# Mean subtraction moved to GpSimd, table fetches ahead of waits, and three changes of order in a two-layer conv/pooling/FFN trunk

**Profiler page.** One profiled execution on the slowest core, in us unless ns is written; L12 is line 12 of the kernel. 1 busy time (PEld: TensorE's weight loads), 2 busy tenths in 40 slices (PEclk: granted clock), 3 DMA queues, 4 the chain that ended last, 5 costly groups with the idle time before them and its releaser, 6 DMA issues.

```text
span 1456.3 us, 23798 instructions; the slowest of 8 cores (1441.8 to 1456.3 us)
## 1 busy us (share of the span) xinstructions
PE 1297.5 (89%) x8312; PEld 725.3 (50%) x8312; DVE 776.8 (53%) x1255; ACT 517.8 (36%) x918; POOL 40.0 (3%) x73
## 2 busy tenths in 40 slices
PE   1689798577999999999999989789999999999995
PEld 0245565333545555555555455455555555555552
DVE  1257354365866554344445566686544444444677
ACT  1253367557554321011111556786211111111433
POOL 0000000000000000000000000000000000000000
PEclk9799899688999999999999998899999999999998
DMA  7872776682000402946430004042240401200213
GB/s 141 183 166 36 137 136 113 109 162 40 1 1 1 88 1 43 164 93 93 89 68 19 0 7 82 1 88 47 42 88 1 66 0 26 42 1 1 44 48 141
DMA packets 58193, 94.86 MB, mean 65 GB/s; under 512 B 20448, under 2 KB 50272, under 8 KB 51168
## 3 DMA queue, kind: packets, MB, share of 16 engines
q0 software_dynamic: 17104, 67.69, 27.7%
q1 hardware_dynamic: 40976, 25.65, 7.1%
HBM read 144.11 MB, written 8.39 MB: 105 GB/s over the span
## 4 chain that ended last, share of the span: by engine, by line
PE 65%; DVE 10%; DMA 9%; issue 6%; ACT 5%; SPq 3%; DVEq 0%; ACTq 0%; POOL 0%; POOLq 0%
PE ps L783 18%; PE ps L794 18%; PE ps L809 17%; DMA sb<-adaw 4%; DMA sb<-x 3%; DMA sb<-sb 3%; PE ps L722 3%; DVE sb L1169 2%; PE ps L769 2%; SPq L527 2%; DVE sb L1083 1%; PE ps L755 1%; PE ps L741 1%; PE ps L738 1%; PE ps L823 1%
## 5 line engine op out<-in xcount | busy, mean ns | idle before, releaser
L1169 DVE SCALAR_TENSOR_TENSOR sb<-ps,sb 128x416 f32<-128x416 f32 (+2 forms) x560 | 347.4, 638 | 33.2 <-PE ps L769 9.9
L783 PE MATMUL ps<-sb 128*128 128x416 bf16 (+2 forms) x1760 | 355.4, 343 | 6.4 <-ACT sb L947 4.8
L809 PE MATMUL ps<-sb 128*128 128x416 bf16 (+2 forms) x1760 | 347.0, 336 | 9.3 <-DVE sb L1169 4.7
L794 PE MATMUL ps<-sb 128*128 128x416 bf16 (+2 forms) x1760 | 352.1, 341 | 0.0
L1163 DVE TENSOR_TENSOR sb<-ps,sb 128x416 bf16<-128x416 f32 (+2 forms) x220 | 128.5, 584 | 408.1 <-PE ps L794 372.5
L979 ACT ACTIVATE sb<-ps 128x416 f32<-128x416 f32 (+2 forms) x220 | 112.1, 510 | 566.9 <-PE ps L783 566.3
L783 PEld LDWEIGHTS ps<-sb 128*128 128x128 bf16 x1760 | 168.9, 97 | 149.0 <-issue 12.6
L794 PEld LDWEIGHTS ps<-sb 128*128 128x128 bf16 x1760 | 168.9, 96 | 144.6 <-issue 3.0
L809 PEld LDWEIGHTS ps<-sb 128*128 128x128 bf16 x1760 | 168.6, 97 | 144.7 <-issue 15.9
L902 ACT ACTIVATE sb<-sb 128x416 bf16<-128x416 f32 (+5 forms) x240 | 120.1, 537 | 108.6 <-DVE sb L1169 50.3
L947 ACT ACTIVATE sb<-sb 128x416 bf16<-128x416 f32 (+2 forms) x120 | 85.8, 729 | 52.8 <-DVE sb L1097 52.8
(11 more groups left out here) (66 smaller groups left out, 711.8 us busy)
## 6 DMA issues: line engine op xcount, KB each, us to landing
sb<-adaw POOLq DMA_DIRECT2D x24, 1024.0 KB, 10.8
sb<-wg POOLq DMA_DIRECT2D x8, 1024.0 KB, 10.0
sb<-wu POOLq DMA_DIRECT2D x8, 1024.0 KB, 16.0
sb<-wd POOLq DMA_DIRECT2D x8, 1024.0 KB, 20.6
sb<-x SPq DMA_DIRECT2D x4, 1664.0 KB, 17.4
sb<-w POOLq DMA_DIRECT2D x6, 1024.0 KB, 15.5
y<-sb SPq DMA_DIRECT2D x3, 1664.0 KB, 6.2
sb<-sb SPq DMA_DIRECT2D x48, 65.5 KB, 3.2
```

Source lines behind the costliest of these rows:

```text
L783: m = e.matmul(cols(pair_banks(s)[0], n), ring[slot_of(L, p)][0][:, kc, fi * 128:(fi + 1) * 128], uv(k, j, kc), start=kc == 0, stop=kc == ...
L794: m = e.matmul(cols(pair_banks(s)[1], n), ring[slot_of(L, p)][1][:, kc, fi * 128:(fi + 1) * 128], uv(k, j, kc), start=kc == 0, stop=kc == ...
L809: m = e.matmul(bank_of(s)[:, :n], ring[slot_of(L, p)][2][:, fi, do * 128:(do + 1) * 128], z[:, fi, :n], start=fi == 0, stop=fi == nf - 1)
L1169: e.scalar_tensor_tensor(xv(k, j, c), cols(bank_of(s), n), gate, xv(k, j, c), ALU.mult, ALU.add).then_inc(dve_x.sem, 1)
```

**Starting point.**

| what | value |
|---|---|
| median time before | 1455.9 us |
| lowest time before | 1455.26 us |
| the profiled execution's own time | 1457.87 us |
| span of its slowest core (core 4) | 1456.3 us |
| spans of the 8 cores | 1441.8 to 1456.3 us |
| TensorE matmul busy | 1297.5 us (89%) |
| VectorE busy | 776.8 us (53%) |
| ScalarE busy | 517.8 us (36%) |
| GpSimd busy | 40.0 us (3%) |
| chain of waits, by engine | PE 65%, DVE 10%, DMA 9%, issue 6%, ACT 5%, SPq 3% |

**Task.**

```python
def layer_norm(x, g, b):
    mu = jnp.mean(xf, axis=-1, keepdims=True)
    var = jnp.mean(jnp.square(xf - mu), axis=-1, keepdims=True)
    y = (xf - mu) * lax.rsqrt(var + EPS)
    return y * g + b

def conformer_conv(h, ...):               # layer 0's token mixer
    a, g = jnp.split(h @ w1 + b1, 2, axis=-1)
    u = a * jax.nn.sigmoid(g)
    u = depthwise_causal_conv_31(u) + b_dw
    u = jax.nn.silu(layer_norm(u, ln_g, ln_b))
    return u @ w2 + b2                    # D = 1024

def swiglu_ffn(h, w_gate, w_up, w_down):  # D_FF = 2816
    return (jax.nn.silu(h @ w_gate) * (h @ w_up)) @ w_down

for i in range(2):
    mod = jax.nn.silu(c) @ ada_w[i] + ada_b[i]
    sh_m, sc_m, g_m, sh_f, sc_f, g_f = jnp.split(mod, 6, axis=-1)
    h = rms_norm(x, norm_mix_g[i]) * (1 + sc_m) + sh_m
    y = conformer_conv(h, ...) if i == 0 else multiscale_pool(h, ...)
    x = x + (1 + g_m) * y
    h = rms_norm(x, norm_ffn_g[i]) * (1 + sc_f) + sh_f
    x = x + (1 + g_f) * swiglu_ffn(h, ...)
return rms_norm(x, final_g)
```

**Modification.** In the LayerNorm of tiles 2, 3 and 4, GpSimd subtracts the mean (`centred`) where VectorE did; VectorE keeps the multiplication. Around every root, ScalarE runs an activation of one element per partition on the constant EPSB into a scratch buffer DUM: a Sqrt ahead of the wait for the statistics (for the LayerNorm, ahead of the wait for the variance), and a Silu (Sigmoid for the first norm) behind the root. The steps `rc a3 0` now stand ahead of `mods 9`; the squares of tile 1 stand between the LayerNorm's chunks of tile 0; `mods 10` and `mods 11`, which stood ahead of rounds 1 and 3, stand at 0.7 of rounds 1 and 2. The last two pieces of layer 1 run tile by tile.

```diff
--- before.py
+++ after.py
@@ -181,19 +181,20 @@
 def order():
 
     out = first_order()
-    out += [("mods", 9), ("der", 0, "ffn"), ("ada", 10), ("w2", 1), ("wt", 0, 0), ("wt", 0, 1)]
+    out += [("rc", "a3", 0), ("mods", 9), ("der", 0, "ffn"), ("ada", 10), ("w2", 1), ("wt", 0, 0), ("wt", 0, 1)]
     before = None
+    first = [t for c in range(NCH) for t in (("ln", 0, c), ("sq", "a3", 1, c))]
     for k in range(NTL + 3):
         tracks = []
         if 2 <= k < NTL + 2:
             tracks += [(norm("f0", k - 2)[:2], AFTER, AFTER), (norm("f0", k - 2)[2:], AFTER + 0.1, AFTER + 0.5)]
         if k < NTL:
-            tracks.append((lnorm(k) if k else lnorm(0)[2:], 0.3 if k > 1 else 0, 0.95))
-        if k + 1 < NTL:
+            tracks.append((lnorm(k) if k else first, 0.3 if k > 1 else 0, 0.95))
+        if 1 <= k < NTL - 1:
             tracks.append((sq("a3", k + 1), 0.6, 1))
-        if k in (1, 3):
-            n = 10 + k // 2
-            out += [("mods", n), ("ada", n + 1)] + ([("der", 0, "gf")] if k == 3 else [])
+        if k in (1, 2):
+            n = 9 + k
+            tracks.append(([("mods", n), ("ada", n + 1)] + ([("der", 0, "gf")] if k == 2 else []), 0.7, 0.7))
         if k == NTL + 1:
             tracks.append(([("wt", 0, 2)], 0, 1))
         pw2 = with_squares([("pw2", k - 1, do) for do in range(NCH)], "f0", k - 1) if 1 <= k <= NTL else []
@@ -246,8 +247,8 @@
         if u == at[NTL - 1] + 3:
             out.append(("wt", 1, 2))
         before = unit
-    units = [(1, p, j) for p in range(1, NP - 2) for j in TILES] + [(1, NP - 2, j) for j in range(3)]
-    units += [(1, NP - 1, 0), (1, NP - 1, 1), (1, NP - 2, 3), (1, NP - 1, 2), (1, NP - 1, 3), (1, NP - 2, 4), (1, NP - 1, 4)]
+    units = [(1, p, j) for p in range(1, NP - 2) for j in TILES]
+    units += [(1, p, j) for j in TILES for p in (NP - 2, NP - 1)]
     done = []
     for unit in units:
         fin = before[:2] == (1, NP - 1)
@@ -360,6 +361,8 @@
         SQZ = view(Z_off, [NCH, 416], BF16)
         PSB = [ps[:, b * 512:(b + 1) * 512] for b in range(8)]
 
+        DUM = view(carve(3 * 30 * 4), [3, 30], F32)
+
         def pv(name, i=0, n=1):
             return PVS[:, PV[name] + i: PV[name] + i + n]
 
@@ -436,7 +439,8 @@
         dve_der = Ev(sem("dve_der"), [(L, w) for _, L, k in of("der") for w in ((k, "gm2") if k == "gm" else (k,))])
         dve_var = Ev(sem("dve_var"), [(j, i) for j in TILES for i in range(2)])
         dve_rs = Ev(sem("dve_rs"), of("rc"))
-        dve_cen = Ev(sem("dve_cen"), of("ln"))
+        dve_cen = Ev(sem("dve_cen"), [s for s in of("ln") if s[1] < 2])
+        pool_cen = Ev(sem("pool_cen"), [s for s in of("ln") if s[1] >= 2])
         dve_tb = Ev(sem("dve_tb"), TBS)
         dve_u = Ev(sem("dve_u"), of("pw1"))
         dve_mask = Ev(sem("dve_mask"), of("mask"))
@@ -620,6 +624,15 @@
                     e.dma_start(out=d[:, :nf, :],
                                 in_=wd_d[L, :, f0 * D:(f0 + nf) * D].rearrange("p (f c) -> p f c", f=nf)).then_inc(d_rg[2][s], 16)
 
+                def centred(s):
+                    _, j, c = s
+                    n = ncols("a3", j)
+                    i = TBS_I[s]
+                    if c == 0:
+                        e.wait_ge(act_mean.sem, act_mean.at[j])
+                    e.wait_ge(act_tb.sem, act_tb.at[TBS[i - 2]])
+                    e.tensor_tensor(cols(TB[i % 2], n), uv("a3", j, c), cols(MEAN, n), ALU.subtract).then_inc(pool_cen.sem, 1)
+
                 ada(2)
                 ada(3)
                 e.wait_ge(d_x[0], 16)
@@ -640,6 +653,8 @@
                         w2(s[1])
                     elif s[0] == "wt":
                         weights(s[1], s[2])
+                    elif s[0] == "ln" and s[1] >= 2:
+                        centred(s)
                     elif s[0] == "pool":
                         e.wait_ge(pe_out.sem, pe_out.at["dn", 0, NP - 3, NTL - 1, NCH - 1])
                         e.dma_start(out=PW, in_=pw_d.rearrange("p (g k c) -> p g k c", g=4, k=2)).then_inc(d_pw, 16)
@@ -907,6 +922,8 @@
                     rs = rs_buf(k)
                     same = [t for t in of("rt") if rs_buf(t[1]) is rs]
                     i = same.index(s)
+                    if k != "a3":
+                        e.activation(DUM[:, 0, of("rt").index(s):][:, :1], EPSB, AF.Sqrt)
                     e.wait_ge(pe_stat.sem, pe_stat.at["st", k, j])
                     if i:
                         t = last_use(*same[i - 1][1:])
@@ -918,10 +935,13 @@
                             e.wait_ge(dve_tb.sem, dve_tb.at[t])
                     if k == "a3":
                         e.copy(MEAN[:, :n], bank_of(("st", k, j))[:, :n]).then_inc(act_mean.sem, 1)
+                        e.activation(DUM[:, 1, of("rt").index(s):][:, :1], EPSB, AF.Sqrt)
                         e.wait_ge(dve_var.sem, dve_var.at[j, 1])
                         e.activation(rs[:, :n], rs[:, :n], AF.Sqrt, bias=EPSB[:, 0:1]).then_inc(act_rt.sem, 1)
                     else:
                         e.activation(rs[:, :n], bank_of(("st", k, j))[:, :n], AF.Sqrt, bias=EPSB[:, 0:1]).then_inc(act_rt.sem, 1)
+                    if k != "fin" or j < NTL - 1:
+                        e.activation(DUM[:, 2, of("rt").index(s):][:, :1], EPSB, AF.Sigmoid if k == "a1" else AF.Silu)
 
                 def normed(s):
                     _, k, j, c = s
@@ -1114,9 +1134,13 @@
                     n = ncols("a3", j)
                     if c == 0:
                         e.wait_ge(dve_rs.sem, dve_rs.at["rc", "a3", j])
-                    tb = tb_free(s)
-                    e.tensor_tensor(cols(tb, n), uv("a3", j, c), cols(MEAN, n), ALU.subtract).then_inc(dve_cen.sem, 1)
-                    e.wait_ge(dve_cen.sem, dve_cen.at[s])
+                    tb = TB[TBS_I[s] % 2]
+                    if j >= 2:
+                        e.wait_ge(pool_cen.sem, pool_cen.at[s])
+                    else:
+                        tb_free(s)
+                        e.tensor_tensor(cols(tb, n), uv("a3", j, c), cols(MEAN, n), ALU.subtract).then_inc(dve_cen.sem, 1)
+                        e.wait_ge(dve_cen.sem, dve_cen.at[s])
                     e.tensor_tensor(tb[:, :n], tb[:, :n], rs_buf("a3")[:, :n], ALU.mult).then_inc(dve_tb.sem, 1)
 
                 def glu(s):
```

**After the run.** The edit saved 0.99% of the run time.

The kernel with the change took 1442.4 us (median), the kernel before 1455.58 us beside it: a ratio of 0.9901, with a 95% interval of 0.9883 to 0.9919. The forecast was 1443 us. All times, ratios and means in this document are of executions in the fast state; executions in the slower state, in which the cores of one half of the chip show a lower granted clock (up to 1638 us for the kernel before), are left out. In the profiled executions the slowest core's span went from 1456.3 to 1442.2 us, and the mean of the eight cores' spans from 1449.5 to 1433.2 us.

The account below looks back on a forecast made before the run. The prediction took TensorE (89% busy) as the bound, but latency of ScalarE and VectorE chains as what counts where the change acts. Terms 5 + 2 + 4 + 2.3 = 13 us gave 1443 us, 1430 to 1455 us in 8 of 10 cases.

Parts of the forecast that it names:

- LayerNorm of tiles 0 and 1: First LayerNorm tiles: tile 1's statistics come about 7 us sooner; 5 us kept, as block 11's ada product waits for its DMA.
- GpSimd's subtractions: Tiles 2 to 4: moving them frees 14 us of VectorE; with the prefetched tables this gives about 2 us.
- strongest way to the other side: Tiles 2 to 4: GpSimd subtracts slowly, VectorE waits behind the late ada block, TensorE starves: about 1462 us.
- The pooling stage: Pooling's products waited 20.7 us for scaled chunks; about three such waits shorten by one table load each, 4 us.
- spreading the final norms: Final norms, run tile by tile in the last pieces: saves 1 us.
- the last norm: Last norm, at the kernel's end: saves 1.3 us.

**Why the total was right, and the places were not.**

The main cause of the gain is the loads of ScalarE's function tables, 1.28 us each, which the change fetches under the waits. With these fetches alone the kernel took 0.9929 of the time before (0.9914 to 0.9944), with the whole change 0.9901 (0.9883 to 0.9919); the mean of the eight cores' spans fell by 9.8 us with the fetches alone and by 17.3 us with the whole change. Of the other parts, neither the changes of order alone (0.9959 to 1.0006) nor the last pieces by tile alone (0.9988 to 1.0015) were clear of 1, and without GpSimd the whole change took 0.9921 (0.9900 to 0.9942). In the mean of the cores' spans the order gives 2.4 us and the tiles 0.6; the other 4.5 us came only with the parts together. The forecast had 13 us and 13.2 were measured (1455.58 to 1442.4 us), but it reached them by errors that cancel: that it was so close was luck.

- **The first norms.** The forecast had nothing for them, and 3.4 us came from there (142.9 to 139.5 us up to the first convolution product, mean of the eight cores). Here the table fetched back behind the root counts: with the root's table alone fetched, the stretch from the end of tile 1's statistics in this norm to that product stayed at 76.4 us (76.6 before), with both at 73.5. The Sigmoid of the first gate had loaded its table only when the product was there, and VectorE had waited for it.
- **LayerNorm of tiles 0 and 1, and the moved ada products.** The forecast was that tile 1's statistics come 7 us sooner, because the reciprocal, a table and the squares do, and that 5 us of it last, since the product of ada block 11 (`mods 11`) waits for a DMA that starts no sooner. 5.5 us were won and 3.1 lost again, so 2.4 us lasted, half of the term. The loss came as reasoned, but larger: the trace shows 14.81 us of idle TensorE at that product, where it had been 2.74 us, and the DMA was issued 47.0 us after tile 0's first mean product on core 4, against 48.2 before. With the order alone the wait was 12.53 us, the loss 2.1 us, and the kernel took 0.9983 (0.9959 to 1.0006) of the time before. The gain had a condition that the forecast did not name: before the change TensorE waited 10.1 us (mean of the cores) for the product `mods 10`, right ahead of tile 1's statistics. With the fetches alone, which leave that wait in place, they came only 1.1 us sooner; with the order alone, which moves the product behind them, 4.7 us.
- **GpSimd's subtractions.** The forecast gave them and the tables together 2 us, because TensorE was busy for 91.94 of 98 us there; 5.0 us came. But they are not GpSimd's. With VectorE subtracting again and all else as changed, the stretch took 136.3 us, just as with GpSimd; with the fetches alone it took 139.4 us, and with the order alone 141.8 (141.3 before). So fetches and order give it together; why the two give more than the fetches alone stays open. GpSimd's subtractions took 0.95 to 1.40 us each where VectorE's had taken 0.583, and VectorE, in order, waited 12.9 us for it on core 4, nearly the 14 us that it had been spared. The forecast's strongest way to the other side, a slow GpSimd behind the late ada block, did occur, but cost no time that can be measured. The Trainium skill says in "SBUF — State Buffer", section "Who interferes with whom", that a VectorE instruction with two inputs in SBUF contends with a GpSimd instruction that reads SBUF. This case's trace agrees: VectorE's multiplication of two SBUF operands took up to 1.369 us beside GpSimd's work, and at most 0.594 us without it. Where the two ran together for most of a multiplication, the one that had started second was the long one: VectorE's 1.256 us at 324.73 us behind a subtraction from 324.57, GpSimd's 1.347 us at 329.58 behind a multiplication from 329.52.
- **The pooling stage.** This is the step that failed outright: 4 us were forecast from roots whose table no longer loads behind the statistics, and nothing came (168.5 us before, 169.3 after). The forecast had counted loads per root and not which roots follow each other. At three places two norms stand back to back here, and one load had served both roots; the fetch of Silu behind the first puts two loads between them, so the second starts 2.3 to 2.4 us after its statistics where it had started 0.5 to 0.6 us after them. Without Silu's fetch between such pairs the stage took 163.6 us, 5.7 less, of which up to 3.2 us, as an estimate, are TensorE's clock (16.6 us at 1.2 GHz in place of 23.0). The forecast of 4 us was thus there to be had in this stage, and was given back by the fetch behind the root.
- **The last units and the end.** The forecast was 1 us for spreading the final norms and 1.3 us for the last norm. From the last pooling product to the last down product 4.9 us came (446.2 to 441.3), of which 3.3 are the fetches' (442.9 us with them alone). Spreading alone was worth nothing (446.0 us; ratio 1.0002, 0.9988 to 1.0015): each final norm then stands free, and VectorE waits the full 2.75 us for its root at three of the five, where two of the five had waited only 0.96. With the table in place that wait is 1.47 us. The 1.6 us more that the whole change has over the fetches alone are for the most part TensorE's clock: ahead of the last down products TensorE idles for 1.3 us and not for 2.0 to 2.1, and a stretch of 3.4 us at 1.2 GHz behind that wait, which all eight cores have with the fetches alone, is gone. In a kernel with the same order where three cores kept that stretch, it cost them 1.4 us. The last norm gave about 0.8 us at its root and 0.1 us at the end: its root starts 0.94 us after the statistics and not 1.71, since ScalarE is still busy with squares when it should fetch. Where the rest of it went, between the last output chunks and their stores, is not known.

What stays open: where the 3.1 us come from that fetches and order together have over the fetches alone in the stretch of GpSimd's subtractions; whether the total gains too when Silu's fetch between two roots is left out (0.9880, 0.9837 to 0.9923, against 0.9901); and whether a place for the ada product of block 11 behind tile 2's projection would keep the other 3.1 us, those lost ahead of that projection.

**What to carry to other kernels.**

A table load of ScalarE that stands behind a wait is latency for every engine that waits for the result in order, however idle ScalarE is on average: fetch the table with a one-element activation ahead of the wait. Before fetching the other table back, look at what ScalarE does next in its own order; where it is the first function again, the fetch back costs two loads. And taking work off an engine that isn't what a stretch waits for wins nothing, even if it is 14 us of it. Before moving work ahead of an engine's wait, look for the next wait in that engine's own order: here the statistics came sooner only because a product that waited for a DMA was moved out of their way too.

**What was new about the hardware.**

A change of table cost 1.283 us and nothing else that the trace shows: on core 4 after the change a load starts at 836.61 us, as the activation ahead of it ends, and the activation behind it starts at 837.90, 1.29 us later. The Trainium skill, in "ScalarE: Activation LUTs", section "What ACT_TABLE_LOAD costs", adds a drain of about 1,380 ns to every switch; no row here shows one, and the measured 1.283 us is what counts in this kernel. GpSimd's subtraction of 416 columns, bf16 and f32 in and f32 out, took 0.952 us in the median of 24, 1.6 times VectorE's 0.583. TensorE's granted clock fell from 2.4 to 1.2 GHz for 3.4 us behind a single idle time of 2.0 to 2.1 us near the end, on 7 of 8 cores before the change and on all 8 with the fetches alone; behind 1.3 us in the same place it fell on none with the whole change, and on 3 of 8 in the kernel without Silu's fetch between two roots.
